# Query rows and index stage ahead of the keys, key picking spread between projections, features and inversion, attention merged with the whole recurrence

## The chip, the cores and the metric

One Trainium2 chip, all 8 NeuronCores, one launch. Every core runs the same program on its own 64 output rows; nothing is exchanged between cores. The metric is device microseconds (us) of the slowest core, as the median of several runs. Engines: TensorE (PE), VectorE (DVE), ScalarE (ACT), GpSimd (POOL) and SyncE (SP), which issues most DMAs.

## The reference, cut to what matters

A hybrid block over 528 tokens (16 meta + 512), width 1024, float32. `p = h @ w_in` feeds two groups of heads:

- A, sparse attention: `q = rms(c_q) @ w_uq`, `q_idx = rms(c_q) @ w_iq`, `k, v = rms(c_kv) @ w_ukv`, `k_idx = layer_norm(...)`; `score = sum_h w_h * relu(q_idx_h . k_idx)`; the 132 best keys of each query (`topk = min(256, T // 4)`), then softmax attention with ALiBi over these keys, 8 heads.
- B, RWKV-7: keys, values, decays and learning rates of all tokens by projection and token shift; the recurrence `S = S * w + (S a) b^T + v k^T`, `y = S r`, 8 heads of 64.

Then `w_out`, layer norm, a gated ConvFFN (`w_ffn_up` 1024 x 5632, `w_ffn_down` 2816 x 1024) and a second layer norm.

```python
score = jnp.einsum('bqhs,bqh->bqs', rel, wi_b)
_, sel = lax.top_k(score, topk)
...
S = S * w_t[:, :, None, :] + sa[..., None] * bv_t[:, :, None, :] + v_t[..., None] * k_t[:, :, None, :]
```

## The kernel before, in words

Each core needs queries only for its last 66 rows (`WIN`, 64 own rows and 2 of history), but keys, values and the recurrence for all tokens. Tokens go in 9 chunks of 64 (`NCH`), solved in 5 pairs (`PAIRS`: the meta chunk alone, then four pairs).

The order of the work is one hand-written list, `MIXERS` (function `mixers`), of steps `(kind, index)`. Every engine walks the same list and does what its own table `mine` holds for the kind. Steps that need PSUM are numbered in list order and use four slots of two banks in turn: a job's first matmul waits until the job four before it has been read out (`begin`, `evacuated`). So an engine that reads PSUM late holds up PE four jobs on. Two lists are interleaved by `merged`, in proportion to the sums of hand-given weights.

The kinds that matter here:

- `p name`: a projection of all 528 tokens on 128 columns of `w_in`, 48 matmuls (3 products of split operands, 8 depths, 2 halves). Its weights come by SP's queue into a ring of 4 raw buffers (`load_unit`), ACT makes the high part (L896), DVE or POOL the low part (L499), up to two projections ahead (`due`). Names: `k0`..`k3`, `v0`..`v3` of the recurrence, `wa` (decay and rate), `ki` (index keys), `kv` (attention keys and values).
- `pw`, `pwT`: the 68 rows of the window times 896 columns (query rows, RWKV receptance, gate), 8 raw weight units of 448 KB, each released to the ring by PE (`units_used`), L1726; then ACT copies the rows (`window_rows`) behind `high_parts(due("pw"))`, which waits for the two next projections' weights; PE turns them (L1734).
- `kmean`, `kvar`: layer norm of the index keys (DVE chain L1271 to L1279); `ssq`, `widx`, `qi`: index queries; `ix 0..7`: index scores per head, ReLU on ACT, sum on DVE (L1294).
- `top 0..16`: picking keys, DVE alone: a MAX8 (L1303) and a MATCH_REPLACE8 (L1306) per round of 8 keys, 17 rounds.
- `sq`, `th`, `ss`, `a`, `z`, `scan`, `pow`, `kn`, `ft`: squares and norms of the keys, rates, decays, their running sums and powers; `ft j` makes the features of two heads (DVE L1322 to L1334, POOL L814).
- `ba 0..4`: chunk matrices I+N per pair (DVE mask L1359); SP sends their 32x32 blocks through DRAM to one block per partition (`Ni`); `invb`, `inv 0..9` invert them column by column on DVE (L1397, L1399; POOL does part of the columns), `inv0` on POOL the meta chunk's; the result returns through DRAM (L640, L644), which releases `u0 1`.
- `qp`, `kp 0..3`, `vp 0..2`: queries, keys, values of the attention; `sskv`: their norm (DVE L1283, L1284).
- `tk`, `ka` (token-major transposes L1812, matrix from keys), `u0`, `nu`, `u` (solve), `kx`, `qg`, `hy`, `zy` (state), per pair: the recurrence.
- `S`, `E`, `V`, `T`, `O` per head: logits (PE), exponential (ACT), 1/sum (DVE), transposed and scaled probabilities (PE), output (PE).

Order before: k0 k1 k2 k3 wa, ki, ss, a, z and scans, pow, features with v0 among them, `pw`, `pwT`, `ba` with v1 and kv, index keys, v2, `qi`, v3, the eight `ix`, `qp`; then the inversion merged with the first pairs and `kp`, `vp`; then `top 0..5`; then the recurrence of pairs 1 to 4 (from `u0 1`) merged with `top 6..16` followed by the attention. The output projection, gate and ConvFFN follow (`mix`, `gate`, `val`, `down`).

SP's queue is in order too: weights of all projections and `pw`; blocks of N; inverse of the meta chunk; first units of `w_out`; after the inversion the inverses back, then the gate weight, residual rows and gains, then waits for `vp`, `kp`, `qp` before two more weight units.

Of the kernel before, what the change touches and what calls it, by code (L numbers as in the profile page):

```python
# [44 lines left out]
HALF = T // 2  # L45
# [94 lines left out]
EARLY_TOP = 6  # L140
# [27 lines left out]
def mixers():  # L168

    steps = projections("k0")  # L170
    for j in range(NJ):
        steps += projections(f"k{j + 1}" if j < NJ - 1 else "wa") + [("sq", j)]
    steps += [("th",)] + projections("ki") + [("ss",)] + all_of("a")
    for j in range(NJ):
        steps += [("z", j), ("scan", j)]
    steps += all_of("pow")
    steps += [("kn", 0), ("kn", 1), ("ft", 0)] + projections("v0") + [("kn", 2), ("ft", 1), ("kn", 3), ("ft", 2)]
    steps += [("pw",), ("ft", 3), ("pwT",), ("ba", 0), ("ba", 1)] + projections("v1") + [("rd",), ("ba", 2), ("ba", 3)]
    steps += projections("kv") + [("ba", 4), ("kmean",), ("ssq",)] + projections("v2")
    steps += [("kvar",), ("widx",), ("qi",), ("invb",), ("sskv",), ("inv0", 0)] + projections("v3") + [("inv0", 1)]  # L180
    steps += all_of("ix", HEADS) + [("qp",)]
# [9 lines left out]
NO_SLOT = ("rd", "invb", "sq", "th", "top", "scan", "pow", "ft", "inv0", "inv", "V", "E")  # L191
# [47 lines left out]
POOL_UNITS = [0, 2]  # L239
# [22 lines left out]
N_MEAN = 17  # L262

# [24 lines left out]
def layer(nc, x_rows, real, far, ln_in_g, ln_in_b, w_in, q_norm_g, w_uq, kv_norm_g, w_ukv, w_iq,  # L288
# [3 lines left out]
    with ExitStack() as ctx:  # L292
# [26 lines left out]
        def lay(at, parts=False, **shapes):  # L319
# [62 lines left out]
        Ti, Tp = ptmp[:, 0:256], ptmp[:, 256:512]  # L382
# [14 lines left out]
        gains, gains_q, hx, half_mean, quarter_mean, signs, sums, means = lay(  # L397
            SIZE - 4440, gains=(4, OWN_COLS), gains_q=(2, QUART), hx=(ROW_COLS,), half_mean=(P,), quarter_mean=(P,),
            signs=(2, 3), sums=(2, 6), means=(2, 6))
# [17 lines left out]
        raw_rings = ((w_raw, RAW), (raw_parts, RAW_PARTS), (raw_inv, RAW_INV), (raw_low, RAW_LOW), (raw_keys, RAW_KEYS),  # L417
# [119 lines left out]
        def _(sp):  # L537
# [100 lines left out]
            sp.wait_ge(s("inverted"), 1)  # L638
            sp.wait_ge(s("inverted_pool"), 1)
            sp.dma_start(blocks_out.rearrange("n s t -> n (s t)"), Xi[0:NBLK, :]).then_inc(s("inverses_out"), 16)  # L640
            sp.wait_ge(s("inverses_out"), 16)
            for n, pairs in enumerate(SENT):
                for q in range(4):
                    sp.dma_start(blocks_at(q, pairs), blocks_of(blocks_out, q, pairs)).then_inc(s(f"inverses{n}"), 16)  # L644

            load_units(RAW + RAW_PARTS, RAW_INV)

            product(sp, f"z_{NJ - 1}")
            sp.dma_start(wgate, w_gate_up[0]).then_inc(s("w_gate"), 16)

# [18 lines left out]
            load_units(RAW + RAW_PARTS + RAW_INV, RAW_LOW)  # L669
# [204 lines left out]
        def _(act):  # L874
# [97 lines left out]
            def window_queries():  # L972
                v = window_part("pwT")[:, NJ:NJ + 2, BACK:]
                product(act, "pwT")
                A(aQ[:, :, :], v, ACT.Copy)
                A(tQ[:, :, :], v, ACT.Square).then_inc(s("queries_read"), 1)
                act.wait_ge(s("window_shifted"), 2)
                A(sgd[:, 0:WIN], sgd[:, 0:WIN], ACT.Sigmoid).then_inc(s("gate_in"), 1)
# [28 lines left out]
            def keys(n):  # L1007
                if n == 0:

                    act.wait_ge(s("index_sum"), HEADS)  # L1010
                evacuate(f"kp_{n}", halves(kT[:, n, :]), banks(f"kp_{n}", HALF))
# [106 lines left out]
            mine = {"p": projected, "pw": window_rows, "pwT": window_queries, "ssq": query_roots, "sskv": value_roots, "kmean": key_squares, "kvar": key_roots,  # L1118
# [50 lines left out]
        def _(dve):  # L1169
# [96 lines left out]
            def index_keys():  # L1266

                v0, t1, y = relu[0:IDX, 0, :], relu[0:IDX, 1, :], kiT[0:IDX, :]
                dve.wait_ge(s("decayed"), NJ)
# [325 lines left out]
        def _(pe):  # L1595
# [66 lines left out]

            def projection(job, name):
                u = FIRST[job]
# [6 lines left out]
                for b in range(2):  # L1671
                    if job == f"p_{PROJ[0]}":

                        for i in ((0, 1, 2), (3, 4))[b]:
                            evacuated(pe, f"hT{i}")
                    last = mm(slot(job)[:, 512 * b:512 * b + HALF], [(w, v[:, HALF * b:HALF * (b + 1)]) for w, v in pairs])
                end_job(last, job)
# [38 lines left out]

            def window(job):

                pe.wait_ge(s("window_joined"), 1)
                for k in range(KT_D):  # L1720
# [8 lines left out]
                end_job(last, job)  # L1729
# [221 lines left out]
            for step in MIXERS:  # L1951
                kind, *which = step
                if kind in mine and step != FIRST_STATE:
                    begin(name_of(step))
                    mine[kind](name_of(step), *which)

# [134 lines left out]
```

## Time and profile before

| what | us |
|---|---|
| runs before: median (lowest, highest of 3) | 396.69 (396.33, 398.82) |
| profiled execution, its own time | 399.19 |
| its span on the slowest core (core 7), first to last instruction | 397.5 |
| spans of the 8 cores | 382.4 to 397.5 |
| PE busy / DVE busy / ACT busy / POOL busy, of the span | 327.9 / 208.3 / 126.0 / 82.3 |

All times in rows are us from the start of core 7's span. Busy time of PE says how long matmuls were in the array, not how fast: the granted clock ("PEclk") is 1.00 at 2.4 GHz and 0.50 at 1.2 GHz, and a matmul of the same shape takes nearly twice as long at the lower level. A core's program ends when its last output is stored; before it stands a serial tail (output projection, ConvFFN) that the change does not touch.

### The profile page before, as it was taken

How to read it: one execution, taken by the hardware profiler on the slowest of the kernel's cores; microseconds unless marked ns; L12 is line 12 of the kernel's file. 1: busy time of each engine (PE TensorE's matmuls, PEld its weight loads, DVE VectorE, ACT ScalarE, POOL GpSimd, SP SyncE). 2: the span in 40 equal slices, each digit the busy share in tenths (PEclk: the TensorE clock that was granted, in tenths of full speed). 3: DMA queues.
4: the chain of work that ended last, by engine and by line, in shares of the span. 5: the costliest groups of instructions: out<-in, count | busy, mean ns of one | idle time of the engine just before them, and what ended most of it. 6: DMA issues, size and time to landing. Idle time of an engine off the chain costs nothing.

```text
span 397.5 us, 7465 instructions; the slowest of 8 cores (382.4 to 397.5 us)
## 1 busy us (share of the span) xinstructions
PE 327.9 (83%) x3082; PEld 228.8 (58%) x3082; DVE 208.3 (52%) x368; ACT 126.0 (32%) x233; POOL 82.3 (21%) x150
## 2 busy tenths in 40 slices
PE   0139999997689998994369799999975899999991
PEld 0129999782189875852366688789732333334330
DVE  2989221499963399499989764332143103040303
ACT  1564435792143433532122345312200001211100
POOL 5779612013301188840000000000001000000000
PEclk9999989998969997799555699755599698999997
DMA  6952922003921500961793001995409589995001
GB/s 189 246 134 71 255 53 88 2 0 91 248 60 29 134 15 1 303 229 53 184 209 127 0 4 47 317 320 184 197 0 341 201 260 336 324 364 239 0 0 26
DMA packets 41237, 58.46 MB, mean 147 GB/s; under 512 B 13518, under 2 KB 27619, under 8 KB 41205
## 3 DMA queue, kind: packets, MB, share of 16 engines
q1 hardware_dynamic: 40565, 56.29, 45.9%
q10 hardware_dynamic: 640, 1.71, 1.6%
q8 instruction: 24, 0.39, 0.4%
q14 instruction: 8, 0.07, 0.1%
HBM read 56.13 MB, written 1.33 MB: 145 GB/s over the span
## 4 chain that ended last, share of the span: by engine, by line
PE 43%; issue 24%; DVE 19%; ACT 5%; DMA 4%; POOL 4%; POOLq 0%; DVEq 0%; SPq 0%
PE slot L1606 34%; PE slot L1726 3%; DVE SC L1306 3%; DVE m L1303 2%; DMA xin<-x_rows 2%; PE slot L1689 2%; PE slot L1812 2%; DVE Xi L1399 2%; POOL h_tok L751 2%; DVE ptmp L1397 2%; DMA w_raw<-w_in 2%; POOL mv L740 1%; DVE TOK L1427 1%; DVE kiT L1273 1%; DVE tKv L1283 1%
## 5 line engine op out<-in xcount | busy, mean ns | idle before, releaser
L1606 PE MATMUL slot<-hT_hi,w_hi 128*128 128x264 f32 x176 | 53.0, 301 | 0.0
L1606 PE MATMUL slot<-hT_hi,w_lo 128*128 128x264 f32 x176 | 52.1, 296 | 0.0
L1606 PE MATMUL slot<-hT_lo,w_hi 128*128 128x264 f32 x176 | 52.1, 296 | 0.0
L871 POOL TENSOR_TENSOR row_rstd<-row_var,mhalf 128x2 f32<-128x2 f32 (+1 forms) x2 | 2.1, 1066 | 215.7 <-DVE row_var L1539 215.7
L1606 PEld LDWEIGHTS slot<-hT_hi,w_hi 128*128 128x128 f32 x176 | 35.6, 202 | 0.8 <-ACT csig L934 0.4
L1606 PEld LDWEIGHTS slot<-hT_lo,w_hi 128*128 128x128 f32 x176 | 35.6, 202 | 0.0
L1606 PEld LDWEIGHTS slot<-hT_hi,w_lo 128*128 128x128 f32 x176 | 35.5, 202 | 0.0
L1606 PE MATMUL slot<-TOK,N 32*32 32x64 f32 x352 | 21.5, 270 | 13.8 <-issue 10.1
L1639 PE MATMUL slot<-ident,h_tok 128*128 128x128 f32 (+1 forms) x32 | 7.2, 406 | 24.9 <-POOL h_tok L751 24.9
L1606 PEld LDWEIGHTS slot<-TOK,N 32*32 32x32 f32 x352 | 17.7, 141 | 15.1 <-issue 14.6
L499 DVE TENSOR_TENSOR w_lo<-w_raw,w_hi 128x1024 fp32r<-128x1024 f32 x9 | 12.5, 1386 | 19.2 <-ACT w_hi L896 19.0
L1571 DVE TENSOR_TENSOR tap_terms<-gbuf,parT 128x512 f32<-128x512 f32 (+1 forms) x6 | 3.6, 644 | 34.4 <-ACT gbuf L1152 34.4
L1639 PEld LDWEIGHTS slot<-ident,h_tok 128*128 128x128 f32 (+1 forms) x32 | 5.8, 224 | 25.9 <-issue 16.9
L1091 ACT ACTIVATE TOK<-slot 32x512 f32<-32x512 f32 x15 | 8.8, 588 | 34.1 <-PE slot L1606 34.1
L966 ACT ACTIVATE praw<-slot,parT 128x528 f32<-128x528 f32 x9 | 6.3, 701 | 34.5 <-PE slot L1606 27.4
L1726 PE MATMUL slot<-w_raw,h_win 128*68 128x512 f32 (+1 forms) x32 | 14.4, 603 | 2.9 <-DVE Aa L1322 2.0
L896 ACT ACTIVATE w_hi<-w_raw 128x1024 fp32r<-128x1024 f32 x11 | 11.6, 1051 | 16.0 <-DMA w_raw<-w_in 16.0
L814 POOL TENSOR_TENSOR Aa<-Aa,Pp 128x576 f32<-128x576 f32 x4 | 7.2, 1811 | 28.5 <-ACT Pp L1050 19.4
L1606 PE MATMUL slot<-diag,Pb 66*128 66x66 f32 (+2 forms) x80 | 12.7, 326 | 0.0
L1525 DVE SCALAR_TENSOR_TENSOR hx<-hx,slot 128x768 f32<-128x768 f32 (+1 forms) x2 | 1.6, 822 | 20.4 <-PE slot L1689 14.6
L1303 DVE MAX8 m<-SC 66x8 f32<-66x528 f32 x17 | 12.0, 706 | 0.5
L1159 ACT ACTIVATE g_rows<-slot 128x512 f32<-128x512 f32 (+1 forms) x3 | 1.7, 562 | 32.8 <-PE slot L1697 32.8
(359 smaller groups left out, 760.7 us busy)
## 6 DMA issues: line engine op xcount, KB each, us to landing
w_raw<-w_in SPq DMA_DIRECT2D x11, 512.0 KB, 5.9
raw_keys<-w_ffn_up SPq DMA_DIRECT2D x9, 512.0 KB, 9.0
raw_keys<-w_ffn_down SPq DMA_DIRECT2D x7, 512.0 KB, 10.2
raw_parts<-w_ffn_up SPq DMA_DIRECT2D x6, 384.0 KB, 9.6
w_raw<-w_in SPq DMA_DIRECT2D x8, 256.0 KB, 2.7
w_raw<-w_out SPq DMA_DIRECT2D x4, 512.0 KB, 6.9
raw_parts<-w_out SPq DMA_DIRECT2D x4, 512.0 KB, 11.9
raw_pair<-w_ffn_up SPq DMA_DIRECT2D x4, 512.0 KB, 15.2
```

Source lines behind the costliest of these rows:

```text
L499: eng.tensor_tensor(lo, raw_weights(u), hi, ALU.subtract).then_inc(s("low_pool" if u in POOL_UNITS else "low"), 1)
L751: pool.tensor_tensor(v, v, xin[0:ROWS[i], i, :], ALU.add).then_inc(s("normed"), 1)
L896: A(weight_parts(u)[0], raw_weights(u), ACT.Copy).then_inc(s("high"), 1)
L1091: last = A(of_all(rows, p, 1), by_head(job, rows), ACT.Copy)
L1303: then(V.max(best[:, 0, :], sc))
L1306: then(V.match_replace(sc, best[:, int(taken < 8), :], sc, TAKEN))
L1397: then(V.tensor_tensor(new, N3[:, j + 1:BLK, j:j + 1].to_broadcast([r, w, c]), X3[:, j:j + 1, 0:c].to_broadcast([r, w, c]), ALU.mult))
L1399: last = V.tensor_tensor(X3[:, j + 1:BLK, 0:c], X3[:, j + 1:BLK, 0:c], new, ALU.add)
L1606: last = pe.matmul(dst, a, b, start=n == 0, stop=n == len(pairs) - 1)
L1639: last = pe.transpose(slot(job)[:, P * k:P * k + r], token_rows(i)[:, P * k:P * (k + 1)], ident[0:r, 0:r])
L1689: last = pe.matmul(slot(job)[OWN * b:OWN * (b + 1), 0:m], a, raw_weights(u)[:, m * b:m * (b + 1)], start=u == FIRST[job], stop=u == LASTU[ ...
L1726: last = pe.matmul(slot(job)[0:WB, cols], h_win[:, k, :], w[:, cols], start=k == 0, stop=k == KT_D - 1)
```

## The change

The list `mixers` is rewritten; the set of steps that compute is the same, and every engine follows the new order.

- `ki` is the first projection, then `pw` in three pieces (`WINDOW_UNITS`: 2, 3, 3 units) with `kmean` and `kvar` between them, then `pwT`. `k0` and `k1` are computed in two halves (`ph`), with `ssq`, `widx` and five `ix` in front of a second or first half. So the index scores are ready after `k1`.
- `top`: two rounds after each of k2, k3 and wa, two after `ss` (`BEFORE_NORMS`), three after `qp` (`BEFORE_INVERSES`), the last six merged with the inversion.
- `kv` takes `ki`'s place before `ss`; v1 to v3 stand among the features; `ba` follows v3.
- The recurrence from `u0 1` on is merged with the attention alone, so `S 0` stands right behind `u0 1`.
- The gate's sigmoid becomes a step of its own (`sg`). The load of `w_iq` moves from ACT's queue to SP's after unit 10, those of `w_uq`, `w_ukv` from after unit 5 to after unit 12. POOL makes one low part instead of two.
- On SP, residual rows and gains (now behind `index_sum`), the waits for `vp`, `kp`, `qp` and two weight units (`RAW_LOW`) come before the return of the inverses; `RAW_INV` and the gate weight after it.
- Some buffers move (`relu`, `wiq`, `kiT`, `qiT`, `Ti`, `Tp`), so that `keys(0)` on ACT waits for `decayed` and no longer for the index sums.

The order around the points that the text speaks of becomes (steps as name_index):

```
p_ki pwa_0 kmean pwa_1 kvar pw pwT ph_k0 ssq widx p_k0 sq_0 qi ix_0..ix_4 ph_k1 ix_5..ix_7 p_k1 p_k2 sq_1 top_0 top_1 p_k3 ...
... p_kv ss top_6 top_7 a z scan pow kn_0 kn_1 ft_0 p_v0 kn_2 ft_1 kn_3 p_v1 ft_2 p_v2 ft_3 p_v3 ba_0 ba_1 rd ba_2 ba_3 ba_4
sskv qp top_8 top_9 top_10 invb inv0_0 inv0_1 tk_0_0 inv_0 kp_0 tk_0_1 top_11 ka_0 inv_1 ... vp_2 top_16 ka_2 inv_9 bo br
u0_1 S_0 nu_1 E_0 u_1 S_1 V_0 kx_1 E_1 u0_2 qg_1 S_2 V_1 nu_2 T_0 hy_1 E_2 zy_1 S_3 u_2 V_2 T_1 zy_2 O_0 tk_3_0 ...
```

```diff
-    steps = projections("k0")
-    for j in range(NJ):
-        steps += projections(f"k{j + 1}" if j < NJ - 1 else "wa") + [("sq", j)]
-    steps += [("th",)] + projections("ki") + [("ss",)] + all_of("a")
+    steps = projections("ki") + [("pwa", 0), ("kmean",), ("pwa", 1), ("kvar",), ("pw",), ("pwT",), ("ph", "k0"), ("ssq",), ("widx",)]
+    steps += projections("k0") + [("sq", 0), ("qi",)] + all_of("ix", 5) + [("ph", "k1")] + all_of("ix", HEADS)[5:] + projections("k1")
...
+    for name, j in (("k2", 1), ("k3", 2), ("wa", 3)):
+        steps += projections(name) + [("sq", j)] + top(2)
+    steps += [("th",), ("sg",)] + projections("kv") + [("ss",)] + top(BEFORE_NORMS) + all_of("a")
     for j in range(NJ):
         steps += [("z", j), ("scan", j)]
...
+    steps += all_of("pow") + [("kn", 0), ("kn", 1), ("ft", 0)] + projections("v0") + [("kn", 2), ("ft", 1), ("kn", 3)] + projections("v1")
+    steps += [("ft", 2)] + projections("v2") + [("ft", 3)] + projections("v3")
+    steps += all_of("ba", 2) + [("rd",)] + all_of("ba", 5)[2:] + [("sskv",), ("qp",)] + top(BEFORE_INVERSES) + [("invb",), ("inv0", 0), ("inv0", 1)]
     inversion = [("inv", n) for n in range(len(INV_PIECES))]
     first_pairs = stage(0) + stage(1) + solve(0) + turn(0) + stage(2) + [("bo",), ("br",)]
-    steps += merged(merged(first_pairs, all_of("kp") + all_of("vp", 3)), inversion)
+    steps += merged(merged(first_pairs, all_of("kp") + all_of("vp", 3)), merged(inversion, tops))
...
-    return steps + TOP[:EARLY_TOP] + merged(rwkv, TOP[EARLY_TOP:] + attention())
+    return steps + merged(rwkv, attention())
...
+WINDOW_UNITS = (range(0, 2), range(2, 5), range(5, KT_D))
...
-                if u == 5:
+                if u == 10:
+                    sp.dma_start(wiq, w_iq[0].rearrange("(k p) n -> p k n", p=P)).then_inc(s("w_index"), 16)
+                if u == 12:
```

## Rows read from the trace of the kernel before

**Rows 1.** Windows of core 7: us, busy us (x instructions) per engine, PEclk, DMA share, GB/s

```profile
193.06:222.36 29.30, 21.43 (x328) 17.18 (x329) 27.27 (x55) 6.59 (x10) 0.00 (x0) 0.50 0.63 165
222.36:250.70 28.34, 28.24 (x568) 24.15 (x566) 16.17 (x35) 15.82 (x39) 0.00 (x0) 0.95 0.14 47
250.70:285.03 34.33, 33.57 (x407) 29.88 (x403) 10.44 (x27) 7.22 (x27) 0.00 (x0) 0.53 0.80 271
```

**Rows 2.** The chain that ended last, 33 to 112 us: start, us, what

```profile
33.56 38.66 PE slot L1606 x288
...
91.56 10.95 PE slot L1726 x24
102.53 6.41 DMA w_raw<-w_in
...
110.96 1.03 PE slot L1734 x7
```

**Rows 3.** Windows of core 7: one projection, pw, and ss to the first feature

```profile
82.21:88.28 6.07, 6.07 (x49) 5.93 (x48) 5.97 (x9) 5.94 (x14) 0.00 (x0) 1.00 0.00 0
91.56:106.77 15.21, 14.37 (x32) 4.62 (x32) 14.90 (x20) 0.30 (x1) 5.78 (x4) 0.89 0.66 172
73.34:85.23 11.89, 11.89 (x64) 9.72 (x65) 9.31 (x6) 11.79 (x27) 0.00 (x0) 1.00 0.00 0
```

**Rows 4.** Windows of core 7: the four ft, the eight ix, first pairs beside inversion

```profile
85.23:108.15 22.92, 18.67 (x66) 8.22 (x64) 22.50 (x29) 7.59 (x17) 8.36 (x5) 0.93 0.50 130
146.26:155.39 9.13, 8.01 (x33) 3.20 (x33) 8.84 (x10) 5.14 (x9) 7.69 (x15) 0.90 0.07 15
155.31:182.97 27.66, 27.07 (x301) 20.45 (x300) 20.26 (x58) 12.96 (x19) 16.18 (x42) 0.85 0.57 192
```

**Rows 5.** Groups by line, DVE: busy us, mean ns | idle us before

```profile
L499 DVE TENSOR_TENSOR w_lo<-w_raw,w_hi 128x1024 fp32r<-128x1024 f32 x9 | 12.5, 1386 | 19.2 <-ACT w_hi L896 19.0
L1303 DVE MAX8 m<-SC 66x8 f32<-66x528 f32 x17 | 12.0, 706 | 0.5
L1306 DVE MATCH_REPLACE8 SC<-m,SC 66x528 f32<-66x528 f32 x17 | 11.7, 688 | 0.0
L1399 DVE TENSOR_TENSOR Xi<-Xi,ptmp 128x108 f32<-128x108 f32 (+28 forms) x30 | 9.1, 304 | 1.0
L1397 DVE TENSOR_TENSOR ptmp<-Ni,Xi 128x108 f32<-128x108 f32 (+28 forms) x30 | 8.8, 295 | 0.8
L1334 DVE TENSOR_TENSOR KT<-KT,csig 128x576 f32<-128x576 f32 x4 | 7.4, 1861 | 0.0
L1283 DVE RECIPROCAL tKv<-tKv 128x528 f32<-128x528 f32 x1 | 3.4, 3416 | 0.1
L1332 DVE TENSOR_TENSOR BT<-BT,csig 128x576 f32<-128x576 f32 x4 | 3.0, 758 | 0.1
```

**Rows 6.** Timeline of SP and PE, return of the inverses and u0_1

```profile
185.44 0.33 SPq L640 DMA_DIRECT2D blocks_out<-Xi  x1
188.05 4.50 SPq L644 DMA_DIRECT2D N<-blocks_out  x8
...
193.06 1.92 PE L1606 MATMUL slot<-TOK,N 32*32 32x64 f32 x32 [10.08 <-issue]
```

**Rows 7.** Groups by line, PE, 226 to 250 us: S and T

```profile
L1606 PE MATMUL slot<-kT,qT 64*66 64x512 f32 (+1 forms) x16 | 4.6, 404 | 0.0
L1606 PE MATMUL slot<-diag,Pb 66*128 66x66 f32 (+2 forms) x40 | 4.6, 261 | 0.0
```

**Rows 8.** Groups by line, PE, 254 to 285 us: T and O

```profile
L1606 PE MATMUL slot<-diag,Pb 66*128 66x66 f32 (+2 forms) x40 | 8.1, 390 | 0.0
L1606 PE MATMUL slot<-PT,vtok 128*64 128x66 f32 (+2 forms) x50 | 6.8, 322 | 0.0
```

**Rows 9.** The chain that ended last, transposes of tk_3

```profile
222.43 3.30 PE slot L1812 x16
```

**Rows 10.** The cores: span and mean granted clock

```profile
core 3: 382.4 us, clock 0.894
```

More of the change, by code:

```diff
@@ L178, in mixers @@
[L178 to L181, printed above, removed]
+    steps += all_of("pow") + [("kn", 0), ("kn", 1), ("ft", 0)] + projections("v0") + [("kn", 2), ("ft", 1), ("kn", 3)] + projections("v1")
@@ L636, in _ @@
             load_units(RAW, RAW_PARTS)
[L638 to L649, printed above, removed]
+            sp.wait_ge(s("index_sum"), HEADS)
             sp.wait_ge(s("normed_vector"), len(VECTOR_TILES))
@@ L668, in _ @@
             product(sp, "qp")
-            load_units(RAW + RAW_PARTS + RAW_INV, RAW_LOW)
+            load_units(RAW + RAW_PARTS, RAW_LOW)
+            sp.wait_ge(s("inverted"), 1)
+            sp.wait_ge(s("inverted_pool"), 1)
+            sp.dma_start(blocks_out.rearrange("n s t -> n (s t)"), Xi[0:NBLK, :]).then_inc(s("inverses_out"), 16)
+            sp.wait_ge(s("inverses_out"), 16)
+            for n, pairs in enumerate(SENT):
+                for q in range(4):
+                    sp.dma_start(blocks_at(q, pairs), blocks_of(blocks_out, q, pairs)).then_inc(s(f"inverses{n}"), 16)
+            load_units(RAW + RAW_PARTS + RAW_LOW, RAW_INV)
+            product(sp, f"z_{NJ - 1}")
+            sp.dma_start(wgate, w_gate_up[0]).then_inc(s("w_gate"), 16)
             for half in range(2):
@@ L1116, in without_state @@
                 empties(last, job)
-            mine = {"p": projected, "pw": window_rows, "pwT": window_queries, "ssq": query_roots, "sskv": value_roots, "kmean": key_squares, "kvar": key_roots,
+            mine = {"p": projected, "pw": window_rows, "pwT": window_queries, "sg": gate_inputs, "ssq": query_roots, "sskv": value_roots, "kmean": key_squares, "kvar": key_roots,
                     "widx": head_weights, "qi": index_queries, "qp": queries, "kp": keys, "vp": values_made,
@@ L1497, in _ @@
                     low_parts(due(f"p_{which[0]}"))
-                if kind == "pwT":
+                if kind == "pw":
                     low_parts(due("pw"))
@@ L1661, in lora, with first_half, projection_half @@
                 end_job(mm(slot(job)[:, 512:512 + T - EVEN], [(w, wad[rows, EVEN:T])]), job)
+            def first_half(name):
+                projection_half(f"p_{name}", 0)
             def projection(job, name):
+                for b in range(1 if ("ph", name) in MIXERS else 0, 2):
+                    last = projection_half(job, b)
+                end_job(last, job)
+            def projection_half(job, b):
+                if not b:
+                    begin(job)
                 u = FIRST[job]
@@ L1670, in projection @@
                 pairs = in_parts(pairs)
[L1671 to L1677, printed above, removed]
+                if job == f"p_{PROJ[0]}":
+                    for i in ((0, 1, 2), (3, 4))[b]:
+                        evacuated(pe, f"hT{i}")
+                return mm(slot(job)[:, 512 * b:512 * b + HALF], [(w, v[:, HALF * b:HALF * (b + 1)]) for w, v in pairs])
             def arrived_unit(u):
@@ L1715, in row_sums, with window_part_of, window_units @@
                 end_job(last, job)
+            def window_part_of(n):
+                if n == 0:
+                    begin("pw")
+                    pe.wait_ge(s("window_joined"), 1)
+                window_units("pw", WINDOW_UNITS[n])
             def window(job):
-                pe.wait_ge(s("window_joined"), 1)
-                for k in range(KT_D):
+                end_job(window_units(job, WINDOW_UNITS[2]), job)
+            def window_units(job, units):
+                for k in units:
                     arrived, count = raw_arrival(FIRST[job] + k)
@@ L1728, in window @@
                         last.then_inc(s("units_used"), 1)
-                end_job(last, job)
+                return last
             def window_transposes(job):
@@ L1953, in _ @@
                 if kind in mine and step != FIRST_STATE:
-                    begin(name_of(step))
+                    if kind not in ("p", "pw"):
+                        begin(name_of(step))
                     mine[kind](name_of(step), *which)
+                if kind == "pwa":
+                    window_part_of(*which)
+                if kind == "ph":
+                    first_half(*which)
             begin("ym")
```

33 lines of the change are left out of this document (17 added, 16 removed).

## The prediction

> **What bounds the kernel now.** I read the windows by stage first, for what is busy and at which clock, then the chain that ended last, then the groups of DVE, then the queue of SP. The reader is to see four stretches. From 193.06 (`u0 1`) to 285.03 (`O 7`) the recurrence and the attention run, 92 us, in three parts [rows 1]: up to the first `tk_3` transpose PE is busy for 21.4 of 29.3 us at granted clock 0.50, since DVE (27.3 of 29.3) feeds it late while it picks keys; then 28.3 us at nearly full clock; then 34.3 us full of work, but at half clock again. PE bounds the last two parts. From 33.56 to 72 the chain is nothing but projections [rows 2], then come norms and decays; `pw` and its waits follow, and these are waits for weights: the chain goes from L1726 over a DMA of 6.41 us to the first transpose at 110.96 [rows 2]. From there to 146 PE is dense. Behind that DVE is the bound: index keys, index sums, inversion (to 185.4), while PE has its work beside it.
>
> So there are two resources, and the place of each job says what covers it. PE work that stands behind the features covers DVE's chain of features, masks and inversion. The change takes `pw`, the index stage and `kv` from there and puts them ahead of that chain. The picking leaves the stretch in which PE waits at half clock anyway.
>
> **Step 1, until `ss` ends (before: 73.34).** Before there were six projections, 38.66 us [rows 2], and 1.2 us for `ss`. Now seven stand there: 38.66 + 6.07 = 44.7 [rows 2, 3]. `pw` from its start to the first transpose took 110.96 - 91.56 = 19.4 us, though its matmuls took 14.4 [rows 2, 3]. ACT still waits there for the weights of the next two projections, and the first of these gets its ring buffer only when PE has used the fifth unit, so I take the same 19.4. `kmean` and `kvar` (2.2 us) hide partly in that wait: 1.1. `pwT` is 1.0, `ssq`, `widx`, `qi` some 2.9, the eight `ix` 9.1 [rows 4]; after the wait PE starts at half clock: 1.5. Sum: 33.56 + 44.7 + 19.4 + 1.1 + 1.0 + 2.9 + 9.1 + 1.5 + 1.2 = 114.4. The norms of keys start 41 us later than before. Bounds: 38 (all units there at once, PE at 12 us for eight) to 45 (`w_iq`, now on SP, and the units in each other's way). The six picking rounds up to here are 9.2 us on DVE, which is idle in these projections for over 5 us in each (19.0 us in all behind w_hi [rows 5]): they cost nothing.
>
> **Step 2, `ss` to the first feature (before: 11.9 [rows 3]).** A round is 0.71 + 0.09 + 0.69 with gaps, 1.54 us [rows 5]. Two rounds stand between the reciprocal of the norms and the first scan. DVE had 1.0 us idle there, so +2.1; ACT has two copies for `kv` where it had one, +0.6. 14.6: features begin at 129.0.
>
> **Step 3, features and `ba`.** The four `ft` took 22.9 us of pure DVE time [rows 4]; three low parts at 1.39 [rows 5] now stand among them: 27.1. v1 needs the slot of `kn 1`, which the second `ft` frees, so PE waits some 5 us there; v2 and v3 follow DVE's pace. `ft 3` ends at 156.1; `ba 0..4` and their masks end 5.1 later, 161.2. Before, `pw` filled PE in this stretch; that cover is spent.
>
> **Step 4, before the inversion.** Norm of `kv`: reciprocal 3.42 [rows 5], 5.0 with what stands around it; three rounds 4.6; the copy of `invb` 0.8, by which time the blocks are back: 171.6.
>
> **Step 5, the inversion.** The 60 column instructions take 17.9 us [rows 5], 20.0 with their gaps. With them go masks and adds for the first pairs (3.4) and six rounds with the closing two instructions (10.6): 34.0 of DVE, 205.6. PE's part beside it was 27.7 us before, at clock 0.85 and including `qp` [rows 4]; it is done long before, so PE has nothing that covers these rounds. Of the 17 rounds eight are free or nearly so, nine (14 us) are on the path, where before eleven stood beside a PE at half clock and six beside the return of the inverses. The rounds now run beside POOL, which none did before. Bounds: 1.54 each, or longer by what L1334 shows against L1332, the same shape beside a POOL instruction and not, 1.86 against 0.76 [rows 5]; POOL's steps there are short, so nought to 7 us over nine rounds. I take nought.
>
> **Step 6, the return.** From the last column to `u0 1`: the store goes out at 185.44, the eight loads until 192.55, PE starts at 193.06 [rows 6]: 7.65. The moved SP items (waits for `vp`, `kp`, `qp`, gains, two units) are due before the inversion ends: nought, up to 3 if their packets delay the blocks. Behind SP's wait for the inverses stand the three `RAW_INV` units and the gate weight, wanted far later. `u0 1` at 213.2, 20.2 later than before.
>
> **Step 7, recurrence with attention.** In the new list the same eleven jobs of the recurrence stand before `tk_3`, with 4 S, 2 T and 1 O where there were 2 S. At half clock a job of T is 8.1/4 = 2.0, of O 6.8/5 = 1.36; at full clock S and T are 4.6/4 = 1.15 [rows 7, 8], a ratio of 1.76, so S takes 2.0 to 2.1 at half clock. So 21.9 + 4.2 + 4.1 + 1.4 = 31.6 us of PE; one gap of 1.9 stays (`nu 1` to `u 1`, nothing between), others shrink to 1: 34.5 against 29.3. From `tk_3` to `nu_4` there are 9 attention jobs for 11: 28.3 - 2.3 = 26.0. Behind it 8 for 11: 34.3 - 2.1 - 2.0 - 1.4 = 28.8. Together 89.3 for 91.9: 2.6 gained. That is all that the merging gives, because PE is the bound and the clock, not the order, sets its pace. I take PE to be at half clock until `tk_3`, since it comes out of an idle stretch and the same mixture of small tiles kept 0.50 before; bounds at the rivals.
>
> One place differs from a page. The clock was 0.50 up to 222.36 and 0.95 in the mean after it [rows 1], and what PE did at the rise was sixteen transposes against the identity [rows 9]. The Trainium skill ("TensorE: Matmul & The Clock Gate", Part 4: PE-mode transpose) says that transposes do not count as PE-busy in the same way and do not raise the clock. By the row `tk_3` raises it in the new order too; by the page nothing in the mixture would, and the sum would be that of rival C.
>
> **Sum.** 20.2 - 2.6 = +17.6 at the end of the attention. The tail, 285.03 to 397.5, stays. Its weights are prefetched as buffers come free at the same steps of the recurrence; `tk_4` to the end is 38 us for 42, and the nine units freed there have time. Span 415.1, own time 416.8 (1.7 outside the span, as before). The profiled execution was 2.5 above the median; the median becomes 396.7 + 17.6 = 414.3. Predicted: 414. Own range of this case: 404 to 428.
>
> **Rivals.**
> A, faster: the merging keeps PE at full clock. The point that decides is whether PE reaches full clock at the first jobs behind `u0 1`. Then step 7's first part is 31.6/1.76 + 2.9 = 20.9 for 34.5 and the last 28.8/1.76 = 16.4 for 28.8: 26 less, 388. For it: core 3 has a mean clock of 0.894 and is 15 us shorter [rows 10]; 512-column S jobs now stand in that stretch. Against: all parts of small tiles went at 0.50, the last one though PE was busy 33.6 of 34.3 us [rows 1].
> B, half of that: only the first part comes up, somewhere in its middle or at once: 7 to 14 less, 400 to 407.
> C, slower: transposes do not raise the clock; the 26 us stretch takes 18 more (all but the first 2.5 us, which are at half clock anyway, times 0.76): 432. Against it [rows 1, 9].
> D, no change: the DVE chain behind `ss` shrinks by nearly all of the delay, since index keys (9 us), index sums (6.4) and four waits of 3 to 6 us for PE have left it. I counted them out already: `ss` to `u0 1` is 98.8 us where it was 119.7. For no change it would have to be 81; DVE's own instructions in it are 74 from the first feature on, so I see no room unless two steps are off by 8 each: 397.
>
> **How the numbers follow.** Chances: forecast 0.70, A 0.09, B 0.09, C 0.05, D 0.07. A measurement of this kernel tells about 1% from no change (under 392.7, over 400.7). Faster 0.09; same: D and a little of B, 0.09; slower 0.82. The range leaves out A, most of D and C: 400 to 430.
>
> **What would show it.** `ss` ending near 114 (38 to 45 later); PE idle 4 to 5 us before `pwT` again; ba's last mask near 161; `u0 1` near 213 with PE mostly idle for 30 us before it and DVE full; clock 0.50 from `u0 1` to `tk_3`; that part near 34 us; mixing near 89 us in all; a tail of 112 us. Wrong if `u0 1` is before 200, or if PE is at 1.00 right behind it.

## The result: 417.64 us, 5% slower, and the profile after

| kernel | median us | lowest, highest | runs |
|---|---|---|---|
| before | 397.4 | 396.33, 398.82 | 4 |
| changed | 417.64 | 414.45, 420.46 | 4 |

The ratio is 1.0505, with a 95% interval of 1.0413 to 1.0597. Some executions of any kernel here show a lower mean clock on some cores and a longer time (the kernel before once took 426.45 us with cores at 0.75); medians below are of all executions, while ratios and their intervals leave the long ones out. The profiled execution of the changed kernel took 419.07 us, its span is 417.1 on core 0, the longest; the other cores' spans are 405.0 to 413.7.

The four stretches again, windows of core 0 after (columns as in [rows 1]). The first is from the first matmul to the end of `ss`. The next two go from there to the end of the fourth `ft` (the first feature starts at 133.6, inside the second). Then they go to the copy of the blocks, to the last column of the inversion, to `u0 1`, to `tk_3`, and in two parts up to `O 7`:

```profile
34.91:118.76 83.85, 75.06 (x453) 58.32 (x453) 38.46 (x62) 31.06 (x48) 11.09 (x27) 0.90 0.44 111
118.76:141.40 22.64, 21.66 (x93) 17.48 (x94) 19.70 (x22) 19.78 (x44) 1.84 (x1) 0.70 0.00 1
141.40:161.40 20.00, 18.54 (x150) 17.83 (x148) 19.68 (x22) 5.78 (x10) 9.11 (x6) 1.00 0.00 1
161.40:175.90 14.50, 11.79 (x220) 10.26 (x220) 12.32 (x19) 6.54 (x8) 7.25 (x23) 1.00 0.36 76
175.90:211.06 35.16, 21.07 (x229) 13.81 (x228) 32.49 (x90) 7.50 (x11) 17.30 (x51) 0.69 0.81 218
211.06:221.05 9.99, 0.00 (x1) 0.03 (x2) 1.77 (x5) 0.00 (x0) 0.00 (x0) 0.50 0.50 130
221.05:253.03 31.98, 30.41 (x366) 23.42 (x366) 12.36 (x24) 10.05 (x22) 0.00 (x0) 0.50 0.19 63
253.03:280.00 26.97, 26.22 (x536) 22.60 (x536) 11.99 (x24) 13.81 (x33) 0.00 (x0) 0.92 0.16 52
280.00:308.90 28.90, 28.90 (x403) 26.37 (x398) 8.80 (x23) 5.60 (x21) 0.00 (x0) 0.52 0.90 319
```

Against [rows 1]: from `u0 1` to `tk_3` PE is now busy for 30.4 of 32.0 us (21.4 of 29.3 before) and DVE for 12.4 only (27.3 before), at the same clock of 0.50. So the picking has left this stretch and PE has filled it, as planned. What was paid for it stands above: `ss` ends at 118.76 instead of 73.34, and between 161.4 and 211.06 DVE is busy for 44.8 of 49.7 us while PE has work for 32.9.

One core's rows carry luck (from `tk_3` on the clock stayed at 1.00 for 27 to 41 us over the cores of the kernel before, for 24 to 38 us after), so I took the same points on PE's and DVE's timelines of all eight cores. Means, in us:

| part | before | after | difference | predicted |
|---|---|---|---|---|
| first projection to `ss` | 38.6 | 84.1 | +45.5 | +41 |
| `ss` to the last column | 110.3 | 91.9 | -18.4 | -20.9 |
| last column to `u0 1` | 7.1 | 7.4 | +0.3 | 0 (up to 3) |
| `u0 1` to `tk_3` | 29.8 | 32.0 | +2.2 | +5.2 |
| `tk_3` to `O 7` | 59.9 | 52.2 | -7.7 | -7.8 |
| `O 7` to the end | 111.3 | 108.6 | -2.7 | 0 |
| sum | | | +19.2 | +17.6 |

Two of the figures before are raised by a third level of the clock. In the profile of the kernel before all eight cores show a granted clock of 0.81 in the tail, from about 320 us on, cores 0 to 3 for 5 us and cores 4 to 7 for 15 us; cores 6 and 7 show it for 15 us in the first projections too. Windows of core 7 before:

```profile
45.70:60.90 15.20, 15.20 (x114) 15.20 (x114) 2.45 (x2) 6.19 (x9) 3.08 (x3) 0.81 0.45 127
325.60:340.80 15.20, 15.20 (x86) 5.18 (x84) 3.97 (x6) 1.27 (x3) 0.00 (x0) 0.81 1.00 328
```

At 0.81 for 1.00, 15.2 us of dense PE lose 2.9 us and 5 us lose 0.9: 1.9 us in the mean of the eight tails, an estimate from these rows.

The front, up to `ss`, in the chain that ended last, after:

```profile
34.91 7.86 PE slot L1613 x48
42.76 3.01 PE slot L1749 x8
...
52.49 1.66 PE slot L1749 x4
54.17 6.17 DMA w_raw<-w_in
60.36 1.06 ACT w_hi L905
...
83.51 28.30 PE slot L1613 x204
```

It is [rows 2] moved forward: `pw` (L1749, L1726 before), the wait of 6.17 us for the weights of the next projection, then `pwT`. The waits of PE from 60 to 119 us, after (engine, line, waited for, total, times, longest), show two more, in the last two lines, that had no part in my sum:

```profile
PE slot L1757 <- ACT win_rows L890: 5.2, 1, 5.2
PE slot L1613 <- ACT qiT L890: 2.3, 1, 2.3
PE slot L1613 <- ACT relu L890: 1.2, 1, 1.2
```

And the return of the inverses on core 0, SP's queue after (start, length, what):

```profile
180.64 2.52 SPq L576 DMA_DIRECT2D w_raw<-w_out  x4
183.21 2.52 SPq L576 DMA_DIRECT2D raw_parts<-w_out  x4
185.77 1.06 SPq L576 DMA_DIRECT2D raw_parts<-w_ffn_up  x2
186.94 0.63 SPq L650 DMA_DIRECT2D hx<-h_own  x1
...
203.36 0.82 SPq L576 DMA_DIRECT2D raw_low<-w_ffn_up  x2
211.06 0.33 SPq L669 DMA_DIRECT2D blocks_out<-Xi  x1
216.12 4.17 SPq L673 DMA_DIRECT2D N<-blocks_out  x8
```

Before, the units of `w_out` were issued at 156.86 and the store went out alone 29 us later, 2.6 us ahead of its loads [rows 6]. Now the store follows, by 8 us, the last of some 7.6 MB (12 units of 512 KB, and rows and gains of 128 and 32 KB), and on this core it takes 5.06 us. On six of the eight cores it still takes 2.6. The same engines before, windows of core 7:

```profile
178.00:184.00 6.00, 4.97 (x117) 3.61 (x114) 5.29 (x22) 3.33 (x4) 0.00 (x0) 1.00 0.01 3
```

The DMA engines stood still (0.01 busy) when the inversion ended.

### The profile page after: what moved, and what is told of

It reads as the page before. It is cut to its first block, busy times and chain, and to the rows that moved or that the text cites. A ratio compares the mean times of both kernels' runs of the same rounds, so it can differ in the third digit from the quotient of the medians.

```text
span 417.1 us, 7479 instructions; the slowest of 8 cores (405.0 to 417.1 us)
## 1 busy us (share of the span) xinstructions
PE 333.8 (80%) x3082; PEld 233.5 (56%) x3082; DVE 208.2 (50%) x369; ACT 128.7 (31%) x235; POOL 72.4 (17%) x149
## 3 DMA queue, kind: packets, MB, share of 16 engines
q1 hardware_dynamic: 40837, 56.81, 44.8%
## 4 chain that ended last, share of the span: by engine, by line
PE 46%; issue 27%; DVE 8%; DMA 6%; ACT 6%; POOL 3%; SPq 1%; POOLq 0%; DVEq 0%; ACTq 0%
PE slot L1613 39%; DMA real_col<-real 3%; PE slot L1749 2%; PE slot L1704 2%; POOL h_tok L760 2%; PE slot L1835 2%; DMA w_raw<-w_in 1%; DVE KT L1341 1%; DVE KT L1333 1%; POOL mv L749 1%; DMA Ni<-blocks_in 1%; DMA meta_in<-N 1%; SPq L629 1%; ACT w_hi L905 1%; PE slot L1646 1%
## 5 line engine op out<-in xcount | busy, mean ns | idle before, releaser
L1613 PE MATMUL slot<-hT_hi,w_hi 128*128 128x264 f32 x176 | 54.2, 308 | 1.3 <-ACT relu L890 1.2
L1613 PE MATMUL slot<-hT_lo,w_hi 128*128 128x264 f32 x176 | 53.1, 302 | 0.0
L1613 PE MATMUL slot<-TOK,N 32*32 32x64 f32 x352 | 22.4, 275 | 21.3 <-issue 19.7
L1613 PEld LDWEIGHTS slot<-hT_hi,w_hi 128*128 128x128 f32 x176 | 36.5, 207 | 2.8 <-ACT relu L890 1.3
L1613 PEld LDWEIGHTS slot<-TOK,N 32*32 32x32 f32 x352 | 18.4, 144 | 22.5 <-issue 21.8
L1421 DVE SCALAR_TENSOR_TENSOR Lb<-SC,slot 66x528 f32<-66x528 f32 x8 | 5.6, 700 | 24.1 <-PE slot L1613 24.1
L814 POOL TENSOR_TENSOR KT<-KT,praw 128x528 f32<-128x528 f32 x4 | 4.9, 1218 | 60.7 <-ACT KT L976 60.7
L1301 DVE SCALAR_TENSOR_TENSOR SC<-relu,wix,SC 66x528 f32<-66x528 f32 x8 | 6.1, 764 | 15.9 <-ACT relu L890 15.9
L1613 PE MATMUL slot<-kT,qT 64*66 64x512 f32 (+1 forms) x32 | 14.0, 569 | 0.0
L1613 PE MATMUL slot<-diag,Pb 66*128 66x66 f32 (+2 forms) x80 | 13.6, 342 | 0.0
L1749 PE MATMUL slot<-w_raw,h_win 128*68 128x512 f32 (+1 forms) x32 | 12.6, 542 | 0.0
```

The costliest lines, as they stand in the source:

```text
L1301: V.scalar_tensor_tensor(sc, relu[0:WIN, h % 2, :], weights, sc, ALU.mult, ALU.add).then_inc(s("index_sum"), 1)
L1421: empties(V.scalar_tensor_tensor(L, sc, -SLOPES[h], slot(job)[0:WIN, 0:T], ALU.mult, ALU.add), job)
L1613: last = pe.matmul(dst, a, b, start=n == 0, stop=n == len(pairs) - 1)
L1749: last = pe.matmul(slot(job)[0:WB, cols], h_win[:, k, :], w[:, cols], start=k == 0, stop=k == KT_D - 1)
```

## The experiments

All ratios are to the kernel before, run on the same chip in turns. All edits are of the changed kernel unless said.

### The changed kernel on other chips, twice

> The changed kernel again, as the reference of this chip for the others: 414 to 421 us, ratio to the kernel before 1.04 to 1.06 by every theory. Its landmarks (end of ss, start of u0_1, start of tk_3, end of O_7) are what the other runs are compared with: 116 to 119, 214 to 221, 246 to 253, 297 to 309 us over the cores in the first trace.

Measured: 426.44 us, ratio 1.0738 (1.069 to 1.0785), outside what was expected. So it was run again on another chip:

> The changed kernel once more, as the yardstick of this group. The run before of it showed cores 2 to 5 at a granted clock of 0.81 from 330 us on and a tail of 120 to 124 us there, against 109 on the other four cores. If that is a condition of one chip or of some executions and not of the kernel, the ratio is 1.04 to 1.06 here and all eight cores show 1.00 in that stretch. If it belongs to the kernel (more work at full clock), some cores show 0.81 again and the ratio is 1.07.

Measured: 418.92 us (414.21 to 419.64), ratio 1.0551 (1.05 to 1.0601). The profiled execution of the first has its cause in the windows from 340 to 396 us, core 5 and core 0:

```profile
340.00:396.00 56.00, 56.00 (x316) 20.98 (x314) 12.48 (x20) 8.76 (x19) 0.00 (x0) 0.81 0.72 240
...
340.00:396.00 56.00, 55.90 (x360) 21.72 (x360) 13.04 (x21) 9.05 (x19) 0.00 (x0) 1.00 0.73 242
```

At a granted clock of 0.81 in the mean, 316 matmuls fit where 360 did at 1.00. Cores 2 to 5 showed it, and their tails took 122 to 124 us, the others' 108 to 110. The other four executions of that group have cores at mean clocks of 0.76 to 0.83 too. In the second profile core 5 shows 1.00 there, and so do all other profiles of changed kernels; only the kernel before shows 0.81, for up to 15 us, as above. Up to `O 7` the two profiles of the changed kernel are the same (83.1 and 84.2 us of mixing). That the 14 us in the tail are none of the change's follows from the six executions of the second group, 414 to 420 us, whose profile shows 1.00. Why the first group showed it stays open. The yardstick is 1.055.

### The last nine rounds behind the inversion

```diff
-BEFORE_NORMS, BEFORE_INVERSES = 2, 3
+BEFORE_NORMS, BEFORE_INVERSES = 2, 0
-    steps += merged(merged(first_pairs, ...), merged(inversion, tops))
+    steps += merged(merged(first_pairs, ...), inversion) + top(6)
-    return steps + merged(rwkv, attention())
+    return steps + merged(rwkv, tops + attention())
```

> The changed kernel, but the nine rounds of key picking that stood before and beside the inversion now stand behind it: six before u0_1's place in the list, three merged with recurrence and attention. Theory 1 (DVE's chain from the features to the end of the inversion is the bound, PE has nothing left to cover it, each round in it costs its full 1.54 us): u0_1 starts 12 to 14 us earlier than in the changed kernel, near 203; up to tk_3 it takes 1 to 4 us longer, since S_0 waits for three rounds; in all 9 to 12 us less, 406 to 409. Rival 2 (the rounds are hidden, the delay is all moved PE work): u0_1 moves by less than 3 us and the time stays at 415 to 420. Rival 3 (placing the rounds there is the whole loss): back to 397 to 400.

Measured: 419.0 us, ratio 1.0585 (1.0555 to 1.0614). `ss` to the last column fell from 91.9 to 81.8 us, so nine rounds had cost 10.1 of the 13.9 that they take. The rest is the wait for the blocks' return ahead of the inversion, in the waits of DVE from 160 us on, core 0, with the three rounds late and, second, in the changed kernel:

```profile
DVE Xi L1391 <- DMA Ni<-blocks_in: 5.4, 1, 5.4
```

```profile
DVE Xi L1391 <- DMA Ni<-blocks_in: 1.0, 1, 1.0
```

Three rounds had stood in it almost for nothing. But `u0 1` came only 1.6 us earlier behind `ss`: last column to `u0 1` was 15.1 in the mean, not 7.4. And from `u0 1` to `O 7` it took 88.1 us for 84.2, with three rounds in it. SP's queue and a window of core 4 show why `u0 1` gained so little:

```profile
196.40 0.33 SPq L669 DMA_DIRECT2D blocks_out<-Xi  x1
205.81 4.05 SPq L673 DMA_DIRECT2D N<-blocks_out  x8
```

```profile
184.00:214.00 30.00, 16.37 (x217) 10.38 (x216) 23.88 (x65) 6.47 (x10) 7.00 (x20) 0.67 0.89 245
```

The store now takes 9.4 us: the DMA engines are 0.89 busy over these 30 us with units, gains and residual rows. Both theories had missed this. It looks as if the rounds and the backlog of transfers end within 2 us of each other, so that either alone hides the other; the square further down tests it.

### All seventeen rounds late

The same, and no round after `k2`, `k3`, `wa` and `ss`: six behind the inversion, eleven merged with the recurrence and the attention, as before the change.

> The changed kernel with all 17 rounds placed as in the kernel before (six behind the inversion, eleven merged with recurrence and attention), so that only the moved projections, window and index stage differ from before. Theory 1: u0_1 14 to 17 us earlier than in the changed kernel (two rounds before the scans also go, 2 us), near 201, which leaves 10 to 12 us of delay against the kernel before from the moved PE work alone; the stretch from u0_1 to O_7 is as long as before, 85 to 92 us, some 6 us longer than in the changed kernel; in all 406 to 410 us. Rival 2: the full delay remains at u0_1, 414 to 420 us. Rival 3: 397 to 400 us.

Measured: 423.09 us, ratio 1.0665 (1.0629 to 1.0701). `u0 1` came 1.8 us earlier behind `ss`, not 14 to 17, with the same long store (10.0 us). `ss` to the last column was 81.9 us, as with nine late: the eight early rounds cost nothing there. The two behind `ss` do put the first feature off (14.8 us behind `ss` with them, 13.7 without, core 0), by half of the 2.1 I had put. The stretch behind `u0 1` took 88.5 us, 4 more than in the changed kernel.

### The return ahead of the other transfers, with the nine rounds in place and late

```diff
+            <the wait for the inversion, its store and its eight loads>
             product(sp, f"p_{PROJ[-1]}")
             load_units(RAW, RAW_PARTS)
             sp.wait_ge(s("index_sum"), HEADS)
...
-            <the wait for the inversion, its store and its eight loads>
```

> The changed kernel with the return of the inverses on SP's queue moved ahead of the six units RAW_PARTS, the gains, the residual rows and RAW_LOW. Theory (DMA backlog): in the changed kernel 3 MB of units, 1 MB of gains and 1 MB of low units are issued from 183 to 204 us, the DMA engines are 0.9 to 1.1 busy until 213, and the store of the inverses (512 KB) queues behind them. Without them the return takes 7.7 us as in the kernel before, u0 1 comes 2 to 5 us earlier than in the changed kernel, and the time falls by 2 to 5 us. Rival (rounds alone): the return's length is not due to the transfers; u0 1 stays within 1 us. A third: the units that now come later are late in the tail; then u0 1 is earlier and the tail longer than 109 us by as much or more.

> The same, and the last nine rounds of the picking behind the inversion as in the earlier run (six beside the return, three in the recurrence). That earlier run brought the last column 9 to 13 us forward, but u0 1 only 0 to 5. Theory (two limits that lie on each other: nine rounds on DVE, and a backlog of transfers that ends at the same time): with both taken away the last column is near 197.5, the return 7.7, u0 1 near 205 to 206, 11 to 14 us earlier than in the changed kernel; the part with the recurrence is some 4 us longer (three rounds are in it), so the time falls by 7 to 10 us. Rival (only one of the two binds): the sum of the two single effects, 3 to 5 us for the rounds and 2 to 5 for the transfers, 5 to 8 us for u0 1, and 2 to 4 in the time.

Measured: 417.15 us, 1.0552 (1.0505 to 1.0598) with the rounds in place, and 410.78 us, 1.0378 (1.034 to 1.0415) with nine late. With the two kernels above this makes a square. Mean us from the end of `ss` to `u0 1`:

| | nine rounds in place | nine rounds late |
|---|---|---|
| return behind the transfers | 98.5 | 96.9 |
| return ahead of them | 98.5 | 89.0 |

In the kernel with both, SP's queue of core 4 and the same window as above:

```profile
198.45 0.33 SPq L645 DMA_DIRECT2D blocks_out<-Xi  x1
201.23 4.05 SPq L649 DMA_DIRECT2D N<-blocks_out  x8
```

```profile
184.00:214.00 30.00, 19.00 (x247) 12.99 (x247) 28.08 (x74) 6.46 (x10) 8.71 (x24) 0.67 0.41 115
```

One edit is worth nothing, the other 1.6 us, both together 9.5. The theory of two limits that lie on each other holds, and the sum of the single effects (5 to 8 us had been expected of that rival) does not. In the changed kernel itself the backlog costs some 0.5 us (the store takes 3.0 to 3.2 us in the means of three profiles, 2.6 with the return ahead): the rounds cover it. The third theory, late units in the tail, falls: 109.3 and 108.7 us. The three rounds that went into the recurrence took back 5 us there (89.2 for 84.2; 4 had been expected), and the time fell by 8.1 us against the changed kernel's 418.92 on the same chip.

14.5 us of loss remain against the kernel before (396.29 on this chip). By the stretches of this profile the front pays 45.6 us, as in the changed kernel, and the part from `ss` to `u0 1` gives back 28.4. The kernel with all rounds at their old places lost more still (1.0665), so the rest does not lie in the rounds. It lies in the moved projections, window and index stage, or in what else moved with them on SP's queue; that it is the moved work is argued from the stretches, since no run put it back alone.

### PE kept busy up to `u0 1`

```diff
+                if p == 1:
+                    for _ in range(FILL):
+                        mm(slot(job)[:, 0:512], [(ident[:, :], KT[:, 0, 0:512])])
                 pe.wait_ge(s(f"inverses{n}"), 64)
```

> The changed kernel with 14 matmuls of 128x128 by 512 (into u0_1's own slot, overwritten) in PE's idle stretch before u0_1, which compute nothing. They take about 14 us at full clock and PE has 13 to 17 us idle there. Theory 1 with the clock as the pace of the recurrence: if PE enters u0_1 at full clock and the mixture of small tiles and 512-column logits holds it as it does behind tk_3 (for 25 us and more), the part up to tk_3 takes 20 to 24 us where it took 32, in all 8 to 12 us less, 405 to 410. Rival A2 (the mixture drops the clock within some us whatever comes before): no change, 415 to 420, or up to 3 us more where the filler outlasts the idle stretch.

With 14: 425.42 us (414.62 to 431.59), too scattered for a ratio; `u0 1` to `tk_3` 31.8 us in the mean. The fill ended 3 us before `u0 1`, so it was repeated with 18.

> The changed kernel with 18 matmuls of 128 x 128 x 512 on PE ahead of the wait for the inverses, where the earlier run had 14 and these ended 3 us before u0 1. Now they reach up to u0 1 or 1 to 2 us past it. Theory (the mixture itself can't hold the clock): the clock is 1.00 at u0 1 and 0.50 within 6 us behind it, the part up to tk_3 takes 29 to 32 us, the time stays within 1% of the changed kernel. Rival (the idle stretch ahead of u0 1 takes the clock): the clock stays at 1.00, the part takes 20 to 24 us, and the time falls by 8 to 10 us.

Measured: 421.72 us, ratio 1.049 (1.0423 to 1.0557), `u0 1` to `tk_3` 29.9 us for 32.0. Windows of core 0, the first up to `u0 1`:

```profile
211.40:213.40 2.00, 1.65 (x4) 0.38 (x2) 0.00 (x0) 0.00 (x0) 0.00 (x0) 1.00 0.82 129
213.40:215.40 2.00, 2.00 (x36) 1.32 (x36) 0.00 (x0) 0.86 (x2) 0.00 (x0) 1.00 0.85 124
215.40:217.40 2.00, 1.32 (x35) 1.01 (x33) 1.74 (x3) 1.94 (x3) 0.00 (x0) 0.83 0.88 311
217.40:219.40 2.00, 0.82 (x16) 0.85 (x18) 1.02 (x2) 0.50 (x2) 0.00 (x0) 0.50 1.03 420
219.40:243.20 23.80, 23.80 (x287) 18.48 (x282) 9.60 (x20) 6.77 (x17) 0.00 (x0) 0.50 0.04 15
```

PE enters the recurrence at 2.4 GHz and is at 1.2 within 4 us on this core, 1.4 to 5.9 us behind `u0 1` over the eight. From 219.4 on it is busy all the time, and the clock does not rise until `tk_3`. The idle stretch ahead costs the first few microseconds at half clock (2.1 us by the means), not the rest. Which jobs of the mixture lower the clock was not tried.

### The attention at its old places, no rounds in the recurrence

```diff
-    return steps + merged(rwkv, attention())
+    late = [("top", k) for k in range(6, ROUNDS)]
+    return steps + [step for step in merged(rwkv, late + attention()) if step[0] != "top"]
```

> The changed kernel with the attention's jobs at the places in the recurrence where they stood in the kernel before (behind the place of eleven rounds), and no round there. It splits the gain of 5 us behind u0 1 (84 us in the changed kernel, 90 before, mean of the cores) between the merging and the leaving of the rounds. Theory (the rounds' leaving): PE bounds either way, so work that goes later is not lost; the part up to tk_3 falls from 32 to 23 to 26 us, the rest grows by as much, the sum stays at 83 to 86 and the ratio at 1.05. Rival (the merging): with few jobs between the steps of the recurrence PE waits for DVE and ACT there; the part up to tk_3 is 27 us or more, the sum 88 to 90, the ratio 1.06 to 1.07.

Measured: 424.0 us (419.96 to 431.78), ratio 1.0637 (1.0561 to 1.0714). The spans of the profiled cores were 410.8 us in the mean, against 410.0 and 409.5 for the changed kernel. `u0 1` to `tk_3` took 25.9 us, the whole up to `O 7` 85.7. The window of the first part, core 2:

```profile
215.00:240.90 25.90, 21.32 (x328) 17.16 (x328) 7.23 (x12) 7.03 (x11) 0.00 (x0) 0.50 0.28 80
```

By the trace's stretches 4.0 of the 5.5 us gained behind `u0 1` come from the rounds' leaving and 1.5 from the merging. The ratio of whole runs, at the rival's 1.06, leaves more room for the merging than that (0.9% of 397 is 3.4 us), but its interval overlaps that of the yardstick. So the split is known to 2 us or so.

### The kernel before, with two pieces of the inversion earlier

DVE's timeline in the kernel before, core 7, shows an idle stretch that the prediction had passed over (in brackets: idle before, and what ended it):

```profile
158.73 0.38 DVE L1399 TENSOR_TENSOR Xi<-Xi,ptmp 128x84 f32<-128x84 f32 x1
164.80 0.68 DVE L1359 TENSOR_TENSOR KA<-slot,mask 64x512 f32<-64x512 f32 x1 [5.68 <-PE slot L1606]
165.40 0.32 DVE L1397 TENSOR_TENSOR ptmp<-Ni,Xi 128x108 f32<-128x108 f32 x1
```

The next column needs nothing from PE; it only stands behind the mask in the list. Edit of the kernel before:

```diff
-    steps += merged(merged(first_pairs, all_of("kp") + all_of("vp", 3)), inversion)
+    steps += inversion[:2] + merged(merged(first_pairs, all_of("kp") + all_of("vp", 3)), inversion[2:])
```

> The kernel before, with two pieces of three columns of the inversion moved ahead of the first pair's transposes in the order of the work. DVE waits 5.68 us there (158.7 to 164.8) for the first mask of KA, with columns at hand. Theory (DVE bounds from the index sums to u0 1): the inversion ends 5 to 5.7 us earlier, u0 1 comes 5 us earlier, the part up to tk_3 keeps its 29 us, and the time falls by 4 to 6 us, ratio 0.985 to 0.99. Rival (PE bounds there): PE is busy until 183.0 and wants the first KA at 170; a later mask costs it up to 2 us, u0 1 comes 2 to 3 earlier, ratio 0.993 to 0.995. Second rival: the time gained comes back as a longer stretch at half clock; ratio 1.00.

> The kernel before with the two pieces of columns moved ahead, a second time, since its runs in the earlier group spread over 390 to 410 us while its profile showed u0 1 3.7 us earlier and a span 5.4 us shorter in the mean of the cores. Theory: 3 to 6 us less than the kernel before, ratio 0.985 to 0.993. Rival: no difference outside the profiled run, 0.997 to 1.003.

The first time its runs spread over 390.62 to 410.17 us, with no ratio. The second time: 393.38 us, ratio 0.9905 (0.987 to 0.9939). The same place, core 0:

```profile
163.66 0.46 DVE L1399 TENSOR_TENSOR Xi<-Xi,ptmp 128x198 f32<-128x198 f32 x1
164.15 0.68 DVE L1359 TENSOR_TENSOR KA<-slot,mask 64x512 f32<-64x512 f32 x1
```

The wait is gone, `ss` to the last column took 106.5 us for 110.3, the rest behind `u0 1` is as before (90.2 for 89.7). This kernel is the fastest of all here: 1% under the kernel before, an interval that leaves out 1. The first theory's size was 5 us; `u0 1` came 3.9 earlier behind `ss`.

## Why the prediction was right, point by point

The forecast (414, slower) held: its time is 3.6 us under the median measured, and for its +17.6 the cores' means show +19.2. That the sum is this close is in part luck: by the table the parts were off by +4.5, +2.5, +0.3, -3.0, +0.1 and -2.7 us, which nearly cancel. Of the +2.5, 1.8 are core 7's, the one that I read before: 112.1 us there for 110.3 in the mean. Its steps:

- **Step 1, the front: right in kind, 4.5 us too small.** From the first projection to `ss` I had 80.8 us, found were 84.1. `pw` up to the first transpose took 42.60 to 62.37 on core 0, 19.8 for 20.5 (19.4 and 1.1). Behind it PE waited 2.35 us for the copies of `qiT` and 1.23 for a ReLU of the index scores; I had put the index stage at its busy time, as it was in [rows 4], where other jobs stood between. Together 3.6 us, about the 3.3 that were missing. The other 1.2 us of the +45.5 come from core 7 too: this part took 39.8 us there before, for 38.6 in the mean, and core 7 had 15.2 us of it at a clock of 0.81.
- **Steps 2 to 4: right in their sums.** Core 0: first feature 14.8 us behind `ss` (14.6), features 27.8 (27.1), then to the last mask 4.8 (5.1). The norm and its neighbour took 4.2 (5.0), the three rounds 4.6. Two pieces missed. In step 2 the two rounds cost 1.1 us and not 2.1, and DVE's first instruction behind `ss` started 2.6 us after it where it was 1.5 before (+0.6 was put for ACT's second copy), so two errors cancel. In step 4 the blocks were not back by then, DVE waited 1.02 us for `Ni`.
- **Step 5: right for DVE, too much for the path.** From the first column to the last 34.2 us on core 0 (34.0), and a MAX8 took 701 ns in the mean (706 before, [rows 5]), so the rounds beside POOL took no more than elsewhere. The claim that nine rounds, 14 us, lie on the path is shown at 10.1 us: the last six do, the three ahead of `invb` stand in a wait for the blocks. The other eight cost nothing, as the kernel with all of them late shows. For `u0 1` even the 10.1 are too many: with the nine late it came 1.6 us earlier, and 9.5 only with the return ahead of the transfers too.
- **Step 6: the number right, its reason not.** The text said that the moved items of SP are due before the inversion ends. They were issued by then, but not landed: in the changed kernel DMA is 0.81 busy from 175.9 to 211.06, where it was done by 178 before. It cost some 0.5 us in the mean and 2.4 on core 0, the slowest, inside the "up to 3" that the step allowed. Without the nine rounds it cost 7 to 8.
- **Step 7: the sum 3 us too small a gain.** PE's work up to `tk_3` was 30.4 us for the 31.6 counted, the gaps 1.6 for 2.9: 32.0 for 34.5. The 31.6 began from 21.9 us where [rows 1] has 21.4. The rest was 52.2 for 54.8. In the prediction's account "the merging" got the whole gain, and the runs give most of it to the rounds' leaving.
- **The tail: 2.7 us shorter in the mean, predicted the same.** The two profiles with the old order and moved columns show 109.4 and 109.3, the changed ones 108.6 to 109.3 (the one with 0.81 apart), only the profile of before 111.3. Some 1.9 us of this are its stretch at a clock of 0.81, by the estimate above: an execution's own and not the change's.

The rivals. A and B needed full clock behind `u0 1`; the clock was 0.50 there on all cores, and PE kept busy up to `u0 1` held 1.00 for 1.4 to 5.9 us only. C needed that transposes leave the clock where it is. Windows of core 0 after, the four microseconds before `tk_3`, its sixteen transposes, and what follows [rows 9]:

```profile
249.03:253.03 4.00, 4.00 (x36) 3.65 (x35) 0.85 (x2) 1.55 (x5) 0.00 (x0) 0.50 0.00 0
253.03:256.72 3.69, 3.69 (x21) 3.35 (x23) 0.00 (x0) 1.24 (x2) 0.00 (x0) 0.50 0.02 4
256.72:260.72 4.00, 4.00 (x108) 3.22 (x112) 2.40 (x4) 1.77 (x4) 0.00 (x0) 0.93 0.00 0
```

PE was busy for 30.4 of 32.0 us at 0.50 ahead of them; on this core the clock rose at their end. Over the eight cores it rose 1.2 to 4.3 us behind the first transpose, and in all profiles, of the old order and the new, 0.9 to 4.7 us behind it, with two exceptions. On cores 1 and 2 of the kernel with nine rounds late it rose 8.7 us behind it. Core 1 there, the sixteen transposes and what follows:

```profile
246.37:250.10 3.73, 3.73 (x20) 3.70 (x20) 1.72 (x4) 1.02 (x1) 0.00 (x0) 0.50 0.00 0
250.10:255.00 4.90, 4.90 (x79) 4.66 (x78) 1.03 (x2) 1.58 (x4) 0.00 (x0) 0.50 0.01 3
```

By the Trainium skill ("TensorE: Matmul & The Clock Gate", Part 4: PE-mode transpose) transposes do not raise it. The traces of both orders have the rise at the transposes nearly every time, so C's 432 was rightly held at a small chance; they do not show that the transposes are the cause, and not what stands around them. The two exceptions say that sixteen transposes alone are not always enough. D, no change, needed 18 us more out of `ss` to `u0 1` than there were: 99.3 us were found, 98.8 counted, 81 needed.

## What to carry to other kernels

Moving work forward to clear a crowded stretch costs its whole length on the chain if what it is moved past (here the norms of the keys) heads the longest chain. What comes back is less: here 45 us were paid for 24, the tail left out. When an edit brings an engine forward and nothing follows, look for the second limit that ends just behind it, and test the two as a square: one alone and the other alone were worth 0 and 1.6 us at `u0 1` here, both 9.5. And before moving stages, look for a wait in the middle of the bound engine's own queue with independent work behind it: one line moved there gave 1%, where the whole rearrangement lost 5.

## What the runs showed of the hardware that was not expected

- A 512 KB store into a filled set of DMA engines took 9.4 us (0.89 busy), alone 2.6.
- PE at 2.4 GHz fell to 1.2 within 1.4 to 5.9 us of the first recurrence jobs though it had been dense up to them, and a PE busy all the time with this mixture stayed at 1.2 GHz for 24 us.
- Once up, at `tk_3`, the clock stayed at 1.00 for different times on different cores of one execution: 27 us on five cores of the kernel before, 34 and 41 on the other three. Mixing took 91.0 to 92.4 us on the five, 84.7 to 88.4 on the three.
- The granted clock showed a third level, 0.81. Four cores, two of each die, showed it over a whole tail in one execution, which cost 14 us, while the other four stayed at 1.00. In the profile of the kernel before all eight showed it for 5 or 15 us; the other eleven profiles show none.
